# Two halved weight blocks at the start, and a new order of VectorE's and TensorE's work in latent attention

## The edit

At the start both block 0 and block 1 are loaded and split in halves, with semaphores of their own, and TensorE runs block 1 in two parts as it did block 0; the chunks of x are fed, and the first pair squared, at other places of the order. In the first mixer VectorE reads the values out of PSUM ahead of a split. In latent attention VectorE reads the values and queries ahead of the rope key, and the splits are placed elsewhere; TensorE runs block `uq` 1 ahead of turning query 0. Each output share moves to the next round, and splits around the output projection move behind its feeds. `WARM` grows from 18 to 24.

```diff
-WARM = 18
+WARM = 24
-SHARES = {4: (0, 1), 5: (2,), 6: (3,), 7: (4,), 8: (5,), 9: (6,)}
+SHARES = {4: (0,), 5: (1,), 6: (2,), 7: (3,), 8: (4,), 9: (5,)}
...
@@ sync: loads
-            load(raw[0][:, 0:HALF0], w0[:, 0:HALF0], raw0_in)
+            load(raw[0][:, 0:HALF0], first_two[0][:, 0:HALF0], raw_half[0])
             load_x(1)
-            load(raw[0][:, HALF0:WIDE], w0[:, HALF0:WIDE], raw_in[0])
+            load(raw[0][:, HALF0:WIDE], first_two[0][:, HALF0:WIDE], raw_in[0])
             load_x(2)
+            load(raw[1][:, 0:HALF0], first_two[1][:, 0:HALF0], raw_half[1])
             load_x(3)
+            load(raw[1][:, HALF0:WIDE], first_two[1][:, HALF0:WIDE], raw_in[1])
+            load(par[:, DC:NPAR], a["params"][:, DC:NPAR], par_in)
...
-            for i in range(1, RAW):
+            for i in range(2, RAW):
                 weights(i)
-                if i == 1:
-                    load(par[:, DC:NPAR], a["params"][:, DC:NPAR], par_in)
@@ tensor: gemm
-                if i:
+                if i < 2:
+                    pe.wait_ge(lo_half[i], 1)
+                else:
                     pe.wait_ge(w_lo_ready, i + 1)
-                else:
-                    pe.wait_ge(w0_lo_half, 1)
...
-                if i == 0:
+                if i < 2:
                     parts = [range(0, 2), range(2, 4)]
                 for part in parts:
-                    if i == 0 and part[0] == 2:
-                        pe.wait_ge(w_lo_ready, 1)
+                    if i < 2 and part[0] == 2:
+                        pe.wait_ge(w_lo_ready, i + 1)
@@ tensor: latent attention
             gemm(at("uk", 1), xb_hi, xb_lo)
+            gemm(at("uq", 1), xb_hi, xb_lo)
             me.take(rope_ready)
             turned_q(0)
-            gemm(at("uq", 1), xb_hi, xb_lo)
             me.take(rope_ready)
...
             for j in range(MH + 2):
-                if j == 0:
-                    turned_q(1)
...
                 if j + 1 < MH:
                     m_scores(j + 1)
-                if j == 4:
-                    head_read(1)
-                    turned_q(3)
+                if j == 0:
+                    turned_q(1)
                 if j in BETWEEN:
                     gemm(at(*BETWEEN[j]), xb_hi, xb_lo)
                 for c in SHARES.get(j, ()):
                     mo_chunk(c)
+                if j == 4:
+                    head_read(1)
+                    turned_q(3)
...
             me.take(scores_read, 2)
+            mo_chunk(MH - 2)
             mo_chunk(MH - 1)
@@ scalar: the start (first_half and second_half copy half a block each)
             first_feed(0)
-            act.wait_ge(raw0_in, 16)
-            me.give(act.activation(w_hi[0][:, 0:HALF0], raw[0][:, 0:HALF0], ACT.Copy), w0_hi_half)
+            first_square(0)
+            first_half(0)
             first_feed(1)
-            act.wait_ge(raw_in[0], 16)
-            me.give(act.activation(w_hi[0][:, HALF0:WIDE], raw[0][:, HALF0:WIDE], ACT.Copy), w_hi_ready)
-            split(1)
+            second_half(0)
             first_feed(2)
             first_feed(3)
-            for j in range(4):
-                me.give(act.activation(tmp[:, 2 * j:2 * j + 2, :], h[:, 2 * j:2 * j + 2, :], ACT.Square), pair_squared)
+            first_half(1)
+            second_half(1)
+            for j in range(1, 4):
+                first_square(j)
             split(2)
@@ vector: first mixer
                     if j == 2:
-                        split_next(i + 2)
                         me.take(tok_ready)
...
-                    if j > 2:
+                    if j >= 2:
                         split_next(i + j)
@@ vector: the start (first_half and second_half subtract half a block each)
             feed(0, named("norm1.0"), classes=True)
-            v.wait_ge(w0_hi_half, 1)
-            me.give(v.tensor_tensor(w_lo[0][:, 0:HALF0], raw[0][:, 0:HALF0], w_hi[0][:, 0:HALF0].bitcast(F32),
-                                    ALU.subtract), w0_lo_half)
+            first_half(0)
             feed(1, named("norm1.0"), classes=True)
-            v.wait_ge(w_hi_ready, 1)
-            me.give(v.tensor_tensor(w_lo[0][:, HALF0:WIDE], raw[0][:, HALF0:WIDE], w_hi[0][:, HALF0:WIDE].bitcast(F32),
-                                    ALU.subtract), w_lo_ready)
-            split(1)
+            second_half(0)
             feed(2, named("norm1.0"), classes=True)
             feed(3, named("norm1.0"), classes=True)
+            first_half(1)
+            second_half(1)
             split(2)
@@ vector: latent attention (the split leaves keys())
             keys(0)
+            split_next(at("uk", 0))
+            values(0)
+            inverse(0, S)
+            queries(0)
+            split_next(at("uv", 0))
             rope_k()
-            inverse(0, S)
-            values(0)
-            split_next(at("uv", 0))
-            queries(0)
             split_next(at("uq", 0))
+            rope_q(0)
             keys(1)
-            rope_q(0)
             queries(1)
+            split_next(at("uk", 1))
             split_next(at("uq", 1))
...
-                if j - 2 in BETWEEN:
-                    split_next(at(*BETWEEN[j - 2]))
+                if j in (2, 3, 6):
+                    split_next(at(*BETWEEN[min(j - 2, 2)]))
...
@@ vector: output projection
                 feed(j, named("ffn.1"), xb_hi, xb_lo)
-                if j:
-                    split_next(i + j)
+                if j == 1:
+                    split_next(i + 1)
+            split_next(i + 2)
+            split_next(i + 3)
```

More of the change, by code:

```diff
@@ L371, in two_blocks_kernel @@
         x_in = [sem(f"x_in{j}") for j in range(4)]
-        par0_in, raw0_in, w0_hi_half, w0_lo_half = sem("par0_in"), sem("raw0_in"), sem("w0_hi_half"), sem("w0_lo_half")
+        par0_in = sem("par0_in")
+        raw_half, hi_half, lo_half = ([sem(f"{n}{j}") for j in range(2)] for n in ("raw_half", "hi_half", "lo_half"))
         s5_in, s5b_in, pos_in, hot_in, s5c_in = sem("s5_in"), sem("s5b_in"), sem("pos_in"), sem("hot_in"), sem("s5c_in")
@@ L426, in load @@
                 sp.dma_start(dst, src).then_inc(s, 16)
-            w0 = a["weights"][0:WIDE * P].rearrange("(p n) -> p n", p=P)
+            first_two = [a["weights"][j * WIDE * P:(j + 1) * WIDE * P].rearrange("(p n) -> p n", p=P) for j in range(2)]
             xs = a["x"].rearrange("(c p) s -> p c s", p=P)
@@ L1191, in first_feed, with first_square, first_half, second_half @@
                 me.give(ins, x_hi_ready)
+            def first_square(j):
+                me.give(act.activation(tmp[:, 2 * j:2 * j + 2, :], h[:, 2 * j:2 * j + 2, :], ACT.Square), pair_squared)
+            def first_half(i):
+                act.wait_ge(raw_half[i], 16)
+                me.give(act.activation(w_hi[i][:, 0:HALF0], raw[i][:, 0:HALF0], ACT.Copy), hi_half[i])
+            def second_half(i):
+                act.wait_ge(raw_in[i], 16)
+                me.give(act.activation(w_hi[i][:, HALF0:WIDE], raw[i][:, HALF0:WIDE], ACT.Copy), w_hi_ready)
             first_feed(0)
-            act.wait_ge(raw0_in, 16)
-            me.give(act.activation(w_hi[0][:, 0:HALF0], raw[0][:, 0:HALF0], ACT.Copy), w0_hi_half)
+            first_square(0)
+            first_half(0)
             first_feed(1)
-            act.wait_ge(raw_in[0], 16)
-            me.give(act.activation(w_hi[0][:, HALF0:WIDE], raw[0][:, HALF0:WIDE], ACT.Copy), w_hi_ready)
-            split(1)
+            second_half(0)
             first_feed(2)
             first_feed(3)
-            for j in range(4):
-                me.give(act.activation(tmp[:, 2 * j:2 * j + 2, :], h[:, 2 * j:2 * j + 2, :], ACT.Square), pair_squared)
+            first_half(1)
+            second_half(1)
+            for j in range(1, 4):
+                first_square(j)
             split(2)
@@ L1654, in _, with first_half, second_half @@
             v.wait_ge(par0_in, 16)
+            def first_half(i):
+                v.wait_ge(hi_half[i], 1)
+                me.give(v.tensor_tensor(w_lo[i][:, 0:HALF0], raw[i][:, 0:HALF0], w_hi[i][:, 0:HALF0].bitcast(F32),
+                                        ALU.subtract), lo_half[i])
+            def second_half(i):
+                v.wait_ge(w_hi_ready, i + 1)
+                me.give(v.tensor_tensor(w_lo[i][:, HALF0:WIDE], raw[i][:, HALF0:WIDE], w_hi[i][:, HALF0:WIDE].bitcast(F32),
+                                        ALU.subtract), w_lo_ready)
             feed(0, named("norm1.0"), classes=True)
-            v.wait_ge(w0_hi_half, 1)
-            me.give(v.tensor_tensor(w_lo[0][:, 0:HALF0], raw[0][:, 0:HALF0], w_hi[0][:, 0:HALF0].bitcast(F32),
-                                    ALU.subtract), w0_lo_half)
+            first_half(0)
             feed(1, named("norm1.0"), classes=True)
-            v.wait_ge(w_hi_ready, 1)
-            me.give(v.tensor_tensor(w_lo[0][:, HALF0:WIDE], raw[0][:, HALF0:WIDE], w_hi[0][:, HALF0:WIDE].bitcast(F32),
-                                    ALU.subtract), w_lo_ready)
```

(5 more changed lines are left out.)

## The program it belongs to

```python
def _token_mixer(xn, w_in, ...):                       # first layer, xn = rmsnorm(x, norm1)
    u, q, k, v, g_pool, g_attn = jnp.split(xn @ w_in, SPLITS, axis=-1)
...
def mla(hn, positions, w_in, q_norm_g, w_uq, kv_norm_g, w_ukv, w_out):
    proj = hn @ w_in
    cq, ckv, k_rope = jnp.split(proj, [MLA_Q_RANK, MLA_Q_RANK + MLA_KV_RANK], axis=-1)
    q = (rmsnorm(cq, q_norm_g) @ w_uq).reshape(B_, S_, H, MLA_QK)
    kv = (rmsnorm(ckv, kv_norm_g) @ w_ukv).reshape(B_, S_, H, MLA_NOPE + MLA_V)
    q_nope, q_rope = jnp.split(q, [MLA_NOPE], axis=-1)
    k_nope, v = jnp.split(kv, [MLA_NOPE], axis=-1)
...
    q_rope = rotate(q_rope, cos, sin)
    k_rope = rotate(k_rope[:, :, None, :], cos, sin)
...
    # 8 heads, causal softmax over q . k / sqrt(192), p @ v
    return o @ w_out
...
h = h + mla(...)
h = h + conv_ffn(rmsnorm(h, norm_ffn_g[layer]), ...)
```

## The kernel as it stood

| | before |
|---|---|
| median of 3 runs | 1526.46 us (1524.61 to 1528.94) |
| time of the profiled execution | 1528.17 us |
| its span in the trace | 1526.4 us |
| mean granted TensorE clock | 0.993 |
| TensorE matmul busy | 1495.3 us, 98% |
| TensorE weight load busy | 1362.0 us, 89% |
| VectorE busy | 1109.8 us, 73% |
| ScalarE busy | 770.3 us, 50% |
| GpSimd busy | 472.0 us, 31% |
| TensorE's share of the chain that ended last | 92% |

### Its profile

The page is one execution under the profiler, slowest core; times in us unless marked ns, Lnnn a source line. Parts: engine busy times, 40 slices in busy tenths (PEclk is TensorE's granted clock), DMA queues, the critical chain, the costliest instruction groups (busy, mean ns, idle before and its releaser), DMA issues.

```text
span 1526.4 us, 24848 instructions
## 1 busy us (share of the span) xinstructions
PE 1495.3 (98%) x10676; PEld 1362.0 (89%) x10676; DVE 1109.8 (73%) x1170; ACT 770.3 (50%) x871; POOL 472.0 (31%) x288
## 2 busy tenths in 40 slices
PE   7999999999999999999999999999999999899997
PEld 6899999988887999999888889988888888888886
DVE  6656666788778647666888566968987578688863
ACT  6333453656543334544665447356655444566542
POOL 1203400145597607000254723002443000134510
PEclk9999999999999999999999999999999999999999
DMA  6575345555556564366455453335555533355552
GB/s 243 190 219 194 122 163 189 179 182 191 179 184 257 188 228 164 132 235 248 170 190 194 152 179 139 140 111 171 188 194 179 182 126 126 114 190 189 179 191 76
DMA packets 48345, 269.72 MB, mean 177 GB/s; under 512 B 11467, under 2 KB 14795, under 8 KB 19180
## 3 DMA queue, kind: packets, MB, share of 16 engines
q1 hardware_dynamic: 48236, 268.13, 49.8%
HBM read 261.30 MB, written 6.82 MB: 176 GB/s over the span
## 4 chain that ended last, share of the span: by engine, by line
PE 92%; DVE 4%; ACT 2%; issue 1%; DMA 1%; SPq 0%; DVEq 0%; ACTq 0%
PE gemm L559 35%; PE gemm L588 33%; PE aux L588 16%; DVE w_lo L1406 1%; ACT w_hi L1045 1%; PE aux L610 1%; PE gemm L984 1%; PE aux L559 1%; PE gemm L669 1%; DMA raw<-in_weights 1%; PE aux L786 0%; PE gemm L671 0%; PE aux L646 0%; PE aux L659 0%; PE aux L682 0%
## 5 line engine op out<-in xcount | busy, mean ns | idle before, releaser
L1406 DVE TENSOR_TENSOR w_lo<-raw,w_hi 128x2048 fp32r<-128x2048 f32 (+3 forms) x247 | 577.5, 2341 | 197.6 <-ACT w_hi L1045 194.8
L1045 ACT ACTIVATE w_hi<-raw 128x2048 fp32r<-128x2048 f32 (+3 forms) x247 | 458.7, 1858 | 331.8 <-PE gemm L559 214.9
L559 PE MATMUL gemm<-x_two,w_hi 128*128 128x256 f32 x1952 | 355.1, 284 | 0.0
L559 PEld LDWEIGHTS gemm<-x_two,w_hi 128*128 128x128 f32 x1952 | 304.3, 192 | 0.7
L559 PE MATMUL gemm<-x_two,w_lo 128*128 128x256 f32 x976 | 276.1, 283 | 0.0
L588 PE MATMUL gemm<-x_two,w_hi 128*128 128x512 f32 x672 | 234.6, 399 | 0.0
L2098 POOL TENSOR_TENSOR tmp<-tmp 128x512 f32<-128x512 f32 x24 | 36.4, 1518 | 498.8 <-ACT tmp L1072 480.2
L559 PEld LDWEIGHTS gemm<-x_two,w_lo 128*128 128x128 f32 x976 | 187.0, 192 | 0.0
L588 PE MATMUL gemm<-y_two,w_hi 128*128 128x512 f32 x528 | 185.5, 397 | 0.0
L588 PE MATMUL gemm<-x_two,w_lo 128*128 128x256 f32 x672 | 174.9, 281 | 0.0
L2218 POOL TENSOR_TENSOR cv<-cv,rstd 128x512 f32<-128x512 f32 x44 | 116.6, 2649 | 178.2 <-ACT cv L1124 178.2
(11 more groups left out here) (373 smaller groups left out, 2737.6 us busy)
## 6 DMA issues: line engine op xcount, KB each, us to landing
raw<-in_weights SPq DMA_DIRECT2D x223, 1024.0 KB, 4.8
raw<-in_weights SPq DMA_DIRECT2D x16, 768.0 KB, 4.3
raw<-in_weights SPq DMA_DIRECT2D x6, 512.0 KB, 3.7
raw<-in_weights SPq DMA_DIRECT2D x4, 576.0 KB, 3.6
s_inputs<-s_made SPq DMA_DIRECT2D x1, 2048.0 KB, 10.5
s_outputs<-s_cw SPq DMA_DIRECT2D x1, 2048.0 KB, 12.4
s_v<-s_inputs SPq DMA_DIRECT2D x1, 2048.0 KB, 9.3
s_cw<-s_outputs SPq DMA_DIRECT2D x1, 2048.0 KB, 10.8
```

The lines of the kernel that those rows point to most:

```text
L559: mm = pe.matmul(out, lhs, rhs, start=fresh and m == 0, stop=end and m == 2, skip_group_check=True)
L1045: me.give(act.activation(w_hi[i % SPL][:, 0:n], raw[i % RAW][:, 0:n], ACT.Copy), w_hi_ready)
L1406: me.give(v.tensor_tensor(w_lo[i % RAW][:, 0:n], raw[i % RAW][:, 0:n], w_hi[i % SPL][:, 0:n].bitcast(F32), ALU.subtract), w_lo_ready)
```

## On the chip

The edit hardly moved the run time (-0.47%).

The changed kernel took 1519.76 us (median of 6 runs, 1516.6 to 1521.27), beside 1526.27 us for the kernel before on the same chip: ratio 0.9953, 95% interval 0.9939 to 0.9967, 6.5 us faster. In a later sample of 5 runs it took 1516.48 us beside 1527.71 us: ratio 0.9937, interval 0.9923 to 0.9951, 11.2 us by the medians. The profiled execution took 1518.61 us, its span is 1516.8 us at a mean granted clock of 0.997. The forecast was 1513 us, 1508 to 1519.

The account below looks back on a forecast made before the run. TensorE was taken to bound the kernel almost everywhere except the first 30 us and latent attention with its output projection. Savings of 6 + 1 + 3 + 2.5 + 1 = 13.5 us gave 1513 us, range 1508 to 1519.

Parts of the forecast that it names:

- the start: First 30 us: norm's matmuls near 21.5 us instead of 27.52 us, with block 1 fed in halves; 6 us saved.
- the later output shares: Output projection: shares a round later no longer wait for a head read in the same round; 2.5 us saved.
- The stages behind it pass the gain on: After the norm: stages are paced by TensorE and keep the 6 us saved before them; no further gain counted.
- the early read of the values: First mixer: reading the values ahead of the split ends a wait of 1.0 us; 1 us saved.
- Latent attention up to the first scores: Values wait of 2.8 us goes, 24 matmuls save another 2.6 us, VectorE takes part back; 3 us counted.
- The last feed-forward layer: Later splits before the last feed-forward layer give perhaps 1 us.

## Review

### Why the prediction missed its range

The direction was right (faster, with a chance of 0.93). Of the 13.5 us forecast the first sample gave 6.5 us by the medians (1519.76 against 1526.27 us) and a later one 11.2 us (1516.48 against 1527.71 us); by the ratios it is 0.0047 x 1526.27 = 7.2 us and 0.0063 x 1527.71 = 9.6 us. The profiled executions lie 9.6 us apart as well (spans of 1526.4 and 1516.8 us, last norm at 1517.8 and 1508.2 us), so the steps can be read from them. Two steps failed: the start, put at 6 us, gave 2.2 to 3.0 us, and the later output shares, put at 2.5 us, gave 0.3 to 1.7 us, which VectorE's new order took back in the same rounds.

**What made the kernel faster.** The early reading of the values, latent attention and the last feed-forward layer without the new start gave a ratio of 0.996, 6.5 us by the medians (1521.21 against 1527.71 us). The largest piece is VectorE's order at the head of latent attention: between the sums of squares and the first scores the kernel needed 30.5 us before and 25.9 us after (4.6 us). Values read ahead of the inverse and of the rope key ended a wait of 2.8 us and the half clock behind it, in which 24 matmuls had taken 5.46 us. With the new start alone, and this order as before, the wait of 2.8 us was still there and the same stretch took 29.5 us. The new start added 4.7 us beside the same kernel without it (1516.48 against 1521.21 us).

**The start: 6 us forecast, 2.2 us measured** at the token columns (34.8 to 32.6 us) and 3.0 us at the bias tables (41.4 to 38.4 us), where a wait of 0.7 us for the values is gone as well. This was the term that failed first. I estimated the first half of block 1 for 16 us and the norm for 21.5 us, and let TensorE pace everything behind. The half was ready at 17.7 us, since the fourth piece of x landed only at 14.0 us; the norm waited for GpSimd until 24.7 us. What I had left out altogether is that the norm's root stood on ScalarE behind the split of block 4, whose transfer lands at 26 to 27 us. With GpSimd's sum made earlier alone, the norm came at 22.5 us and the token columns waited 2.83 us: nothing gained. With the root ahead of that split the tables came at 36.4 us, 5.0 us earlier than before.

**The stages behind it pass the gain on: not by themselves.** With the new start alone, the values still waited ahead of the tables (1.7 us), the granted clock then fell to 0.52 between 40 and 50 us, the eight table matmuls took 5.99 instead of 3.7 us, and from the tables to the first scores the kernel needed 96.5 us where the kernel before needed 93.2 us. Another 3.3 us went between the last share and the last norm (206.5 against 203.2 us), where a wait ahead of the last feed-forward layer had grown from 1.5 to 3.1 us. So the kernel was slower than before: 1529.6 against 1527.41 us. The same start was worth 4.7 us in company of the other edits, which remove both waits. I had priced the early read of the values at a wait of 1.0 us. That it also keeps the start's gain is argued, not shown: it never ran by itself, and the clock fell behind the tables with the early read too, by 3.4 us in a kernel in which TensorE had not waited at all since 20 us.

**Latent attention up to the first scores: 3 us forecast, 4.6 us measured.** The mechanism was right. Of the 5.4 us in the wait and its slow matmuls I had deducted 2.4 us for a crowded VectorE; ahead of the first scores it took 1.0 us, in a new wait for the rope part of a query, and another 1.6 us in the rounds behind.

**Output shares a round later: 2.5 us forecast, 0.3 to 1.7 us measured, nothing net.** The four waits for heads (2.8 us) did vanish, but the share taken out of round 4 had filled the time in which VectorE turns the last query. TensorE then stood idle for 2.3 us ahead of the third head's values. From the first scores to the last share the kernel needed 47.7 us before and 49.0 us after, 47.6 us in an execution in which the clock did not fall. With the shares and the turns of two queries put back, and VectorE's new order kept, the stretch took 49.3 us at the full clock and the kernel 1518.82 us, no different from the changed kernel: the new order costs 1.6 us here, and the later shares win at most 1.7 us back. With only the second share back in round 4 the wait of 2.3 us halved to 1.1 us and a softmax wait grew by 0.7 us, which fits rounds that are paced by VectorE's softmax: moving TensorE's work in them bought 0.4 us.

**The last feed-forward layer: 1 us forecast, 1.8 us measured,** and the early read of the values 1 us forecast and 1.5 us measured between the tables and latent attention. Together, in the order of time (start, values, head of latent attention, its rounds, last layer): 3.0 + 1.5 + 4.6 - 1.3 + 1.8 = 9.6 us.

**The clock as a term.** I priced waits by their length, but for one. The clock adds a term that differs between executions: one execution of the changed kernel had two stretches of 10 us at 0.83 and a span of 1516.8 us, another none of them and 1513.2 us, with the same wait of 2.3 us in both. The mean clocks of the first sample reach down to 0.994 (1519.5 us), those of the later one to 0.996. On average they were 0.9957 and 0.997; by my estimate that is 0.0013 x 1517 = 2 us of the 3.3 us between the two medians, of which the first lay 0.8 us above my range and the second in it. Which side of the range a sample falls on is so in part luck. The Trainium skill, page "TensorE: Matmul & The Clock Gate", section "What's actually happening", says of the slow matmuls at the start of a kernel that their number varies from run to run. These two profiles show the same at two places further in.

What stays open: why the wait ahead of the feed-forward layer grew from 1.5 to 3.1 us when only the start was changed, what makes the clock fall behind the bias tables, and how often each drop occurs; the profiles are one or two for each kernel.

### What to carry to other kernels

When a stage is to begin earlier, follow the first result it produces through every queue it passes, not only the engine that limits: here a root of 0.5 us stood behind a split that waited for a transfer, and held the bias tables back by 1.5 to 2 us. Before work is moved out of a round, look at what ends last there once it is gone; here shares were moved to end waits of 0.6 to 1.0 us, and one of them had filled 2.3 us of another engine's work. A removed gap can be worth more than its own length: behind the wait of 2.8 us another 2.6 us went at half clock. But do not count on the clock: it also fell where no gap was left.

### What the runs showed of the hardware

- The same kernel ran, behind the same wait of 2.3 us, with the clock at 1.00 or at 0.83 in a stretch of 10 us, 1.7 us lost. Behind the bias tables it fell to 0.83 in the execution that had waited 0.4 us ahead of the token columns, and not in the one that had waited 1.6 us. In the worst profile, with the new start alone, 5.1 us were lost between 40 and 60 us. Behind an idle time of 1.7 us the engine worked without a gap and still stayed at the 1.2 GHz level for most of 10 us.
- The clock also fell in work without a gap: with the root and the squares early TensorE was never idle between 20 and 60 us, and ran at the 1.2 GHz level from 38.8 to 45.6 us, beginning in eight matmuls on 33 rows (3.4 us lost). Wherever it fell between 36 and 50 us, in seven of the ten traces, it did so during or behind these eight matmuls.
- GpSimd and VectorE slow each other. In the changed kernel's second profile VectorE needed 6.34 us for two splits while GpSimd added squares; in the kernel with the early squares, GpSimd idle, each took 2.29 us. GpSimd's three additions took 6.92 us, against 4.66 us before. The Trainium skill, page "GPSIMD Engine Reference", section "1. Specifications", says that GpSimd shares its SBUF interfaces with VectorE and meets contention with instructions that have two SBUF inputs; the trace agrees.
- A short transfer behind long ones in one queue lands late: the fourth piece of x, 256 KB, was issued at 4.2 us and landed at 14.0 us, at 401 GB/s in the stretch of 10 to 20 us. In the kernel before, with one half block of 512 KB less ahead of it, no piece of x took more than 7.3 us from its issue. Block 4, issued at 14.7 us in the changed kernel's second profile, landed at 26.1 us.
